# Converted row tiles by a second transfer, a later memory load and an opening in four pieces

**Profiler page.** One profiled execution on the slowest core, in us unless ns is written; L12 is line 12 of the kernel. 1 busy time (PEld: TensorE's weight loads), 2 busy tenths in 40 slices (PEclk: granted clock), 3 DMA queues, 4 the chain that ended last, 5 costly groups with the idle time before them and its releaser, 6 DMA issues.

```text
span 297.2 us, 4368 instructions; the slowest of 8 cores (294.9 to 297.2 us)
## 1 busy us (share of the span) xinstructions
PE 280.3 (94%) x1630; PEld 245.8 (83%) x1630; DVE 238.9 (80%) x323; ACT 226.6 (76%) x361; POOL 23.0 (8%) x50
## 2 busy tenths in 40 slices
PE   4489999999999999999999999999999999999991
PEld 4489899888897799899888889868888888888880
DVE  0546878899978999878987775959999989998913
ACT  2588999997969998659855755659999678977700
POOL 3000314231001200010000000020000000000001
PEclk9959999999999999999999999999999999999998
DMA  6999995434979999997899498999999999999202
GB/s 125 311 329 335 333 323 151 141 143 141 225 272 308 302 374 320 326 321 246 262 345 311 119 286 312 302 329 327 351 321 254 336 350 325 337 343 338 114 0 71
DMA packets 13974, 79.94 MB, mean 269 GB/s; under 512 B 1664, under 2 KB 2048, under 8 KB 6656
## 3 DMA queue, kind: packets, MB, share of 16 engines
q1 hardware_dynamic: 13952, 79.65, 82.4%
HBM read 79.12 MB, written 0.52 MB: 268 GB/s over the span
## 4 chain that ended last, share of the span: by engine, by line
PE 68%; DVE 8%; ACT 4%; issue 2%; POOL 0%; POOLq 0%; DVEq 0%; ACTq 0%
PE ps L1181 22%; PE ps L1183 22%; PE ps L1182 22%; DVE low L889 4%; PE ps L1344 3%; ACT high L582 1%; DVE low L887 1%; DVE memT_lo L962 1%; DVE res L984 1%; ACT junk L660 0%; ACT L776 0%; ACT sq_junk L564 0%; DVE mix L1080 0%; DVE kd_lo L969 0%; ACT state L768 0%
## 5 line engine op out<-in xcount | busy, mean ns | idle before, releaser
L889 DVE SCALAR_TENSOR_TENSOR low<-raw,cols,high 128x512 fp32r<-128x512 f32 (+3 forms) x80 | 71.7, 959 | 6.4 <-ACT high L582 6.3
L887 DVE TENSOR_TENSOR low<-raw,high 128x1024 fp32r<-128x1024 f32 x56 | 66.6, 1228 | 4.8 <-ACT high L580 4.5
L1181 PE MATMUL ps<-high,actT_hi 128*128 128x512 f32 (+1 forms) x184 | 70.1, 381 | 0.2 <-DVE low L889 0.2
L1182 PE MATMUL ps<-high,actT_lo 128*128 128x512 f32 (+1 forms) x184 | 69.2, 376 | 0.0
L582 ACT ACTIVATE high<-raw,cols 128x512 fp32r<-128x512 f32 (+3 forms) x80 | 64.9, 884 | 3.9 <-PE ps L1183 2.9
L580 ACT ACTIVATE high<-raw 128x1024 fp32r<-128x1024 f32 x56 | 56.4, 1051 | 11.3 <-DMA raw<-in_weights 10.9
L1183 PE MATMUL ps<-low,actT_hi 128*128 128x512 f32 (+1 forms) x144 | 54.4, 377 | 0.0
L1181 PEld LDWEIGHTS ps<-high,actT_hi 128*128 128x128 f32 x184 | 34.6, 188 | 7.1 <-issue 0.6
L1182 PEld LDWEIGHTS ps<-high,actT_lo 128*128 128x128 f32 x184 | 34.6, 188 | 5.9
L1183 PEld LDWEIGHTS ps<-low,actT_hi 128*128 128x128 f32 x144 | 27.1, 188 | 5.1
L889 DVE SCALAR_TENSOR_TENSOR low_extra<-raw_extra,cols,high 128x1024 fp32r<-128x1024 f32 (+1 forms) x20 | 22.3, 1177 | 0.3 <-ACT high L582 0.3
(11 more groups left out here) (209 smaller groups left out, 566.0 us busy)
## 6 DMA issues: line engine op xcount, KB each, us to landing
raw<-in_weights SPq DMA_DIRECT2D x46, 1024.0 KB, 10.4
raw_extra<-in_weights SPq DMA_DIRECT2D x10, 1024.0 KB, 10.7
raw<-in_x_tiles SPq DMA_DIRECT2D x14, 512.0 KB, 17.4
raw_extra<-in_w_ffn_c SPq DMA_DIRECT2D x4, 768.0 KB, 12.1
raw<-in_w_ffn_c SPq DMA_DIRECT2D x4, 768.0 KB, 13.3
wka_raw<-in_w_ka SPq DMA_DIRECT2D x2, 544.0 KB, 8.6
mem_raw<-in_mem SPq DMA_DIRECT2D x1, 1024.0 KB, 19.7
memT_raw<-in_mem_t SPq DMA_DIRECT2D x1, 1024.0 KB, 20.4
```

Of the source, the lines that this page charges most:

```text
L887: ins = nc.vector.tensor_tensor(lo_of(s)[:, cs], raw_of(s)[:, cs], hi, ALU.subtract)
L889: ins = nc.vector.scalar_tensor_tensor(out=lo_of(s)[:, cs], in0=raw_of(s)[:, cs], scalar=g, in1=hi, op0=ALU.mult, op1=ALU.subtract)
L1181: nc.tensor.matmul(dst, fh, mh, start=first, stop=False, skip_group_check=True)
L1182: nc.tensor.matmul(dst, fl, mh, start=False, stop=False, skip_group_check=True)
```

**Old kernel.**

| what | value |
|---|---|
| median of the timed runs | 298.03 us |
| profiled execution | 298.93 us |
| span of the slowest core (the eight: 294.9 to 297.2) | 297.2 us |
| TensorE matmuls busy | 280.3 us (94%) |
| VectorE busy | 238.9 us (80%) |
| ScalarE busy | 226.6 us (76%) |
| GpSimd busy | 23.0 us (8%) |
| bytes moved, mean rate | 79.94 MB, 269 GB/s |

**Computes.**

```python
def reference(x, mem, ...):
    h = rmsnorm(x, norm_mix_pre) @ w_in            # q, k, v, g, a, u, sv
    gla_out = gla_mixer(q, k, v, g, a, ...)        # recurrence over chunks of 64 rows:
    #   loga = log_sigmoid(a @ w_gate_up + b_gate) / 16
    #   S_c = exp(sum loga) * S_(c-1) + (k * exp(cum_end - cum))^T v ;  o = q^T S_c
    sg_out = spatial_gating_mixer(u, sv, ...)      # u * (masked W_s @ layernorm(sv) + b)
    x = x + rmsnorm(concat(gla_out, sg_out) @ w_out, norm_mix_post)
    x = x + rmsnorm(memory_cross_attention(rmsnorm(x), rmsnorm(mem), w_xq, w_xkv, w_xo), ...)
    x = x + rmsnorm(swiglu_ffn(rmsnorm(x), w_ffn_gu, w_ffn_down), norm_ffn_post)
    return x
```

**Patch.**

- The high part of the rows half of each of the seven x slabs is no longer a ScalarE copy: GpSimd issues a second transfer of the same rows from DRAM, float32 into the float32r buffer, once the plain one has landed. VectorE's subtraction stays.
- The queue issues the q slab before memT and mem, and both of these behind all x tiles (mem was issued behind tile 4, memT behind tile 5). ScalarE's squares of mem move from steps 4 and 5 to steps 7 and 8.
- The opening comes in four pieces of 2 x (128 + 272) columns, each with two 128-column parts of the own tile and their two parts of wka, packed on the host; cols stands ahead of the first piece. The tile, wka and cols are used from that buffer, and the regions are placed so that they start at multiples of 128 bytes.
- The first x tile's columns are loaded and split in two halves.
- The layer norm's vectors come as one plain load instead of two broadcasting ones, and ahead of TensorE's first work stand 6 matmuls on constants instead of 10.

```diff
+            first = NCOLS + PIECE
+            sp.dma_start(open_raw[:, 0:first], opening[0:P * first].rearrange("(p n) -> p n", n=first)).then_inc(
+                open_landed[0], 16)
+            for n in range(1, PIECES):
+                a = NCOLS + n * PIECE
+                o = P * a
+                sp.dma_start(open_raw[:, a:a + PIECE], opening[o:o + P * PIECE].rearrange("(p n) -> p n", n=PIECE)).then_inc(
+                    open_landed[n], 16)
+            sp.dma_start(raw_of(0)[:, 0:D // 2], x_tiles[0, 0, :, 0:D // 2]).then_inc(first_landed, 16)
+            sp.dma_start(raw_of(0)[:, D // 2:D], x_tiles[0, 0, :, D // 2:D]).then_inc(slab_landed[0], 16)
             sp.dma_start(res[:, :], x_own).then_inc(own_landed, 16)
             slab(1)
...
             for s in range(2, NPRE):
                 slab(s)
                 rows(s - 1)
-                if s == 4:
-                    sp.dma_start(mem_raw[:, :, :], mem.rearrange("(t p) d -> p t d", p=P)).then_inc(mem_landed, 16)
-                elif s == 5:
-                    sp.dma_start(memT_raw[:, :, :], mem_t.rearrange("p (k n) -> p k n", k=KT)).then_inc(memT_landed, 16)
             rows(NPRE - 1)
+            slab(NR)
+            sp.dma_start(memT_raw[:, :, :], mem_t.rearrange("p (k n) -> p k n", k=KT)).then_inc(memT_landed, 16)
+            sp.dma_start(mem_raw[:, :, :], mem.rearrange("(t p) d -> p t d", p=P)).then_inc(mem_landed, 16)
...
+            def rounded_rows(s):
+
+                pool.wait_ge(rows_landed[s], 16)
+                if s >= NH:
+                    pool.wait_ge(slab_used, s - NH + 1)
+                pool.dma_start(hi_of(s)[:, D:2 * D], x_tiles[s, 1]).then_inc(rounded_landed[s], 16)
+
+            rounded_rows(0)
+            rounded_rows(1)
             for i in range(1, TILES):
+                if i + 1 < NPRE:
+                    rounded_rows(i + 1)
                 total(i)
...
+            for n in range(PIECES):
+                act.wait_ge(open_landed[n], 16)
+                nc.scalar.activation(actT_hi[:, 2 * n:2 * n + 2, :], open_x(n), ACT.Copy).then_inc(own_hi_ready, 1)
+                for k in range(2 * n, 2 * n + 2):
+                    nc.scalar.activation(wka_hi[:, k, :], open_wka(k), ACT.Copy,
                                          scale=col["mix"][:, k:k + 1]).then_inc(wka_hi_ready, 1)
 
-            split_to(0)
+            act.wait_ge(first_landed, 16)
+            nc.scalar.activation(hi_of(0)[:, 0:D // 2], raw_of(0)[:, 0:D // 2], ACT.Copy).then_inc(first_hi, 1)
+            act.wait_ge(slab_landed[0], 16)
+            nc.scalar.activation(hi_of(0)[:, D // 2:D], raw_of(0)[:, D // 2:D], ACT.Copy).then_inc(xT_hi_ready, 1)
+            next_slab[0] = 1
             square_tile(0)
             rstd_log(0)
             rstd_exp(0)
+            read_ka(0)
             split_to(1)
-            read_ka(0)
...
-                if OUTER <= i < NPRE:
-                    split_half(i - 3, 1, x_hi_ready)
...
             def rows_lo(s):
-                split_half(s, 1, x_hi_ready, s + 1, x_lo_ready)
+                dve.wait_ge(rows_landed[s], 16)
+                split_half(s, 1, rounded_landed[s], 16, x_lo_ready)
...
             pe.wait_ge(consts_done, 1)
-            for _ in range(10):
+            for _ in range(6):
                 nc.tensor.matmul(ps[:, 7, KW:KW + P], later[:, :], ident[:, :], start=True, stop=True)
```

More of the change, by code:

```diff
@@ L44 @@
 EXTRA = 4
+VECTORS = [("mem", 8), ("mix", 8), ("x", 8), ("ffn", 8), ("onorm", HEADS), ("bsp", HEADS)]
+NCOLS = sum(w for _, w in VECTORS)
+PIECES = 4
+PIECE = 2 * (P + KA)
 ORDER = [("x", 7), ("q", 1), ("v", 2), ("sv", 2), ("u", 2), ("g", 2), ("K0", 2), ("wo", 4), ("K1", 2),
@@ L80, in width, with build @@
     return 2 * HC if SLABS[s][0] == "C" else SW
-def build(nc, x_tiles, x_own, x_own_t, mem, mem_t, w_ka, columns, weights, w_ffn_c, w_gate, sg_ln_g, sg_ln_b,
+def build(nc, x_tiles, x_own, opening, mem, mem_t, weights, w_ffn_c, w_gate, ln_vectors,
           w_spatial, norm_mix_post, norm_x_post, norm_ffn_post, out):
@@ L94, in build @@
     QUARTERS = 4
-    MEM_NORM, MEM_TURN = range(4, 4 + MT), range(6, 6 + KT // 2)
+    MEM_NORM, MEM_TURN = range(7, 7 + MT), range(6, 6 + KT // 2)
     SQUARED_AHEAD = (1, 2, 3, TILES - 1)
@@ L126, in build @@
         high = sbuf("high", [P, NH, SW], F32R)
[L129 to L134, removed]
+        region(256 - NCOLS * 4)
+        cols_at = region(NCOLS * 4)
+        early = region(32 * K)
+        assert early == cols_at + NCOLS * 4
+        open_raw = place("open_raw", [P, NCOLS + PIECES * PIECE], F32, cols_at)
+        cols = open_raw
+        wka_lo = place("wka_lo", [P, KT, KA], F32R, early + PIECES * PIECE * 4)
+        wka_hi = place("wka_hi", [P, KT, KA], F32R, early + PIECES * PIECE * 4 + KT * KA * 4)
+        kxT_hi = place("kxT_hi", [P, KT, KW], F32R, early)
+        kxT_lo = place("kxT_lo", [P, KT, KW], F32R, early + KT * KW * 4)
         keyT_hi = place("keyT_hi", [P, KT, MT * P], F32R, early)
@@ L142, in build @@
         low_extra = place("low_extra", [P, EXTRA, SW], F32R, early)
-        actT_at = region(4 * K)
-        actT_raw = place("actT_raw", [P, KT, P], F32, actT_at)
-        actT_lo = place("actT_lo", [P, KT, P], F32R, actT_at)
+        actT_lo = sbuf("actT_lo", [P, KT, P], F32R)
         actT_hi = sbuf("actT_hi", [P, KT, P], F32R)
@@ L200, in build @@
         oqT = sbuf("oqT", [P, 2, P])
-        ln_rows = place("ln_rows", [P, 2, VW], F32, late)
+        ln_rows = place("ln_rows", [P, 2, VW], F32, late + 4 * K)
         ident = sbuf("ident", [P, P])
@@ L213, in build @@
         decay = sbuf("decay", [P, 4])
-        VECTORS = [("mem", KT), ("mix", KT), ("x", KT), ("ffn", KT), ("onorm", HEADS), ("bsp", HEADS)]
-        cols = sbuf("cols", [P, sum(w for _, w in VECTORS)])
         col, o = {}, 0
@@ L268, in build @@
         slab_landed = [sem(f"slab_landed{i}") for i in range(NR + EXTRA)]
-        xT_hi_ready, xT_lo_ready, x_hi_ready, x_lo_ready = (sem("xT_hi_ready"), sem("xT_lo_ready"),
-                                                             sem("x_hi_ready"), sem("x_lo_ready"))
+        xT_hi_ready, xT_lo_ready, x_lo_ready = sem("xT_hi_ready"), sem("xT_lo_ready"), sem("x_lo_ready")
         hi_ready, lo_ready, slab_used = sem("hi_ready"), sem("lo_ready"), sem("slab_used")
-        cols_landed, own_landed = sem("cols_landed"), sem("own_landed")
-        ownT_landed = [sem(f"ownT_landed{h}") for h in range(2)]
-        wka_landed = [sem(f"wka_landed{h}") for h in range(2)]
+        own_landed = sem("own_landed")
+        open_landed = [sem(f"open_landed{n}") for n in range(PIECES)]
+        first_landed, first_hi, first_lo = sem("first_landed"), sem("first_hi"), sem("first_lo")
         rows_landed = [sem(f"rows_landed{s}") for s in range(NPRE)]
+        rounded_landed = [sem(f"rounded_landed{s}") for s in range(NPRE)]
         mem_landed, memT_landed, gate_landed, ws_landed = sem("mem_landed"), sem("memT_landed"), sem("gate_landed"), sem("ws_landed")
@@ L312, in build, with open_x, open_wka @@
         act_own, dve_own, pool_own = sem("act_own"), sem("dve_own"), sem("pool_own")
+        def open_x(n):
+            o = NCOLS + n * PIECE
+            return open_raw[:, o:o + 2 * P].rearrange("p (k m) -> p k m", m=P)
+        def open_wka(k):
+            o = NCOLS + k // 2 * PIECE + 2 * P + k % 2 * KA
+            return open_raw[:, o:o + KA]
         def hi_of(s):
@@ L423, in _ @@
                 rows(s - 1)
-                if s == 4:
-                    sp.dma_start(mem_raw[:, :, :], mem.rearrange("(t p) d -> p t d", p=P)).then_inc(mem_landed, 16)
-                elif s == 5:
-                    sp.dma_start(memT_raw[:, :, :], mem_t.rearrange("p (k n) -> p k n", k=KT)).then_inc(memT_landed, 16)
             rows(NPRE - 1)
+            slab(NR)
+            sp.dma_start(memT_raw[:, :, :], mem_t.rearrange("p (k n) -> p k n", k=KT)).then_inc(memT_landed, 16)
+            sp.dma_start(mem_raw[:, :, :], mem.rearrange("(t p) d -> p t d", p=P)).then_inc(mem_landed, 16)
             sp.dma_start(wsT[:, :, :], w_spatial).then_inc(ws_landed, 16)
             for s in range(NR, len(SLABS)):
-                slab(s)
-                if SLABS[s] == ("u", 0):
+                if s > NR:
+                    slab(s)
+                if SLABS[s] == ("sv", 0):
                     sp.wait_ge(mem_squared, MT)
-                    sp.dma_start(ln_rows[:, 0, :], sg_ln_g.broadcast_to([P, VW])).then_inc(ln_landed, 16)
-                    sp.dma_start(ln_rows[:, 1, :], sg_ln_b.broadcast_to([P, VW])).then_inc(ln_landed, 16)
+                    sp.dma_start(ln_rows[:, :, :], ln_vectors.rearrange("p (k n) -> p k n", n=VW)).then_inc(
+                        ln_landed, 16)
                 elif SLABS[s] == ("wo", 0):
@@ L519, in total @@
                                        in1=row_gates[0:1, (i - 1) % 2, :], op=ALU.add).then_inc(total_ready, 1)
+            def rounded_rows(s):
[5 more added lines that the diff above has]
```

(71 more changed lines are left out.)

**Forecast.** TensorE was taken as the bound, save in the opening, bound by arrival and splitting. 298.0 - 2.2 (opening) - 0.8 (clock) + 0.8 (late fourth tile) = 295.8 us, range 293.0 to 298.3.

**Effect.** Run time went up by 1.2%.

The change makes the kernel slower: 1.0124 times the time before, 95% interval 1.0106 to 1.0142. The median of all nine runs is 302.75 us against 297.91 us before.

What follows compares the result with a forecast made beforehand.

Steps and rivals of the forecast that it cites:

- The term for the second reads: Early x tiles: 3.7 MB of second reads, about 11 us of transfer at share 1.00; fourth tile could land late, 0.8 us lost.
- the rival: Early tiles: converting transfers and their GpSimd issue slow plain ones by a third, tiles 1 to 2 us late, 301 us; no chance given.
- a payment: Early transfers: the memory's 2 MB leave the stretch of the second reads and pay part of their cost; no separate size.
- 2.2 us off the path: Opening, up to the first tile's keys: four pieces save about 0.9 us, 0.5 + 0.6 us, and a few tenths.
- 0.8 us of clock: Opening, TensorE's first 24 matmuls: 5.4 us where full clock needs 2.9; at most a third of these 2.5 us gained.
- the 3.0 in the sum: Opening: the forecast's two gains, 2.2 us off the path and 0.8 us by the clock.
- ScalarE's seven copies buy little: About 22 to 73 us: ScalarE loses seven row copies, 7.3 us, but TensorE does not wait for it, so little gain.

**Why the prediction was wrong.**

The forecast was 295.8 us, faster; measured was 1.24% slower, 301.4 us.

**The main cause.** The change reads 3.67 MB a second time, in a stretch in which the transfers are already at a share of 1.00. With those reads taken out and all else of the change kept, the kernel took 297.46 us, 0.9994 times the time before; with them it is 1.0124. Without them core 0's transfers go down to a share of 0.63 from 30 to 40 us; with them they stay full from there to 60 us (1.03 to 1.05). memT, the transposed memory, then takes 17.3 us to land where it takes 10.1 without them, ScalarE waits up to 4.9 us for it in step 7, the last tile's, and by ScalarE's copies of the keys this step takes 9.8 us in the place of 6.0. Plain second reads into buffers that nothing uses took the kernel to 300.49 and 299.86 us, some 3 us over the time before on that chip. So the bytes alone do harm, and by these two runs the greater part of it; on the median core their part is smaller (the memory's row, which ends the mixer, comes 0.9 us later than without second reads, and 2.9 us later with the converting ones).

**The term for the second reads was mis-sized, and looked for in the wrong place.** The prediction priced them rightly at about 11 us of transfer (3.7 MB at 331 GB/s; the profile has 3.6% of 301.0 us, 10.8 us), but booked only 0.8 us of that, for the fourth tile. They cost 3.9 us of the kernel's time. It judged by when the tiles are wanted. The tiles did come late too (see the rival below), but the greatest wait was for memT, which the same change had put behind them, and beside which GpSimd still issued second reads (at 42.4 and 46.5 us on core 0). That the memory's 2 MB left the early stretch was counted as a payment. It isn't one: they are still wanted by step 7, as is the q slab. With the second reads kept, the memory at its old place gave 1.0135 (the rows late), between the tiles and q 1.0203 (the q slab late), behind q 1.0124 (memT late).

**The opening: right up to the first x tile's keys, wrong from there.** Forecast was 2.2 us off the path, and 0.8 us of clock. TensorE began the keys of the first x tile 2.3 us earlier in the changed kernel (13.2 against 15.5 us, the median over the cores) and 2.6 us earlier in the kernel with the opening alone. The sum then took this as a gain of the whole kernel. With the opening alone 1.9 us were left at the keys of the next tile, before which TensorE stood 1.5 us for that tile's low part on core 1 (0.8 us before), and 1.1 us from the fifth tile on. Of this 0.7 us more went when ScalarE's squares of the memory came into steps 7 and 8, where ScalarE was then busy for 10.00 of 10 us. The opening alone took 297.24 us, 0.9993 times before, so that 0.2 us was left of the 3.0 in the sum. With the squares put back one run took 296.12 us, and the stretch from the last keys to the memory's row was 48.7 us again in the place of 49.4.

**The clock's 0.8 us was read from a core that is not typical.** The granted clock of 0.56 from 15 to 20 us was core 0's; five of the eight cores had 1.00 there before. In the changed kernel core 0 had 0.96 in that stretch, but core 1, at 1.00 before, had 0.61 from 9 to 15 us and 0.78 from 15 to 20. No run shows a gain by the clock in the kernel's time.

**That ScalarE's seven copies buy little was right.** TensorE was already issuing nearly all the time there. From the keys of tile 4 to those of tile 7 it takes 21.7 to 21.8 us before, and 21.6 to 21.7 us on the four cores of the changed kernel that no late tile held up. Their 7.3 us were paid for with transfers, which were the scarcer good.

**The rival in the prediction came near.** It said that the converting transfers slow the plain ones, that each early tile comes 1 to 2 us late, and gave 301 us. Its picture was right in part. Against the same kernel without second reads, TensorE began the keys of the last three tiles 1.3 us later on the median core and up to 4.1 us later on core 5, where it had also waited 1.9 us for GpSimd's sum of the first row. On core 1, the slowest, the columns of the fifth x tile kept ScalarE waiting for 2.6 us, and the granted clock was 0.83 from 30 to 40 us. The rest, the wait for memT, was not in it, and that its time of 301 us was met is in part luck. The profile before already showed the transfers' share at 1.00 from 15 to 30 us, and the range should have reached past 301 us, where it ended at 298.3 us.

On the pages. The Trainium skill, page "Trainium Kernel Development and Optimization", section Key Constraints, says that transfers issued by SP, ScalarE and GpSimd run on the same 16 engines and interleave, and that issuing from several saves only issue time. The traces agree: with GpSimd's queue added, the eight cores moved 320 to 336 GB/s from 40 to 50 us, no more than the 319 to 341 of the kernel before from 15 to 40 us, and the landing of memT went from 10.1 to 17.3 us. The Trainium skill, page "DMA: Bandwidth & Descriptors", section SWDGE vs HWDGE vs iDMA, says that a transfer that casts can only be issued by GpSimd, and that a write into float32r from float32 always casts; no run here could show that.

What stays open: how the harm beyond that of the plain bytes splits between the conversion itself, VectorE's wait for it and GpSimd's order; why four cores need 1 us or more longer behind the mixer (on core 4 TensorE waits 1.2 us for VectorE in the attention, which it did not before); and, in the opening, how the loss of the lead splits between ScalarE's new order and the arrival of the tiles.

**What to carry to other kernels.**

Before a copy of an engine is replaced by a second read, look at the transfers' share in that stretch, and set the added transfer time against the room that is left before the next items are wanted. Here 10.8 us were added where the share without them was near 1.00 until 30 us and at 0.63 for the next 10, and each of the three orders that were tried only chose who paid: memT, the tiles' rows or the q slab. And a gain at the first step of a pipeline counts only as far as the next resource lets it: mark the same event in each step of both traces, and see where the distance shrinks. Take the mark on the engine that is the bound, as a mark on another engine also moves with that engine's own order.

**What the runs showed that I had not expected.**

- The converting transfers took about an eighth more of the transfer engines' time than plain ones of the same bytes: 3.5 to 3.7% of the span in three kernels (10.6 to 11.0 us) against 3.2% in one (9.6 us), for 3.67 MB.
- Behind a wait for a landing the granted clock was lower too; what that cost was not measured apart. In the changed kernel's step 7 the granted clock of core 1 was 0.91 from 50 to 60 us and 0.92 in the next 10 us, where the kernel before had 1.00 in both; and where the q slab was late, core 0 had 0.76 from 60 to 70 us.
- TensorE's clock fell in the opening after the change too, on core 1 from 10.4 to 17.0 us, though its gaps there were 1.6 us and under: matmuls then stood 0.23 us apart, and 0.12 us behind it. The same core was at 1.00 in this stretch before, and its keys of the first x tile, now begun 1.2 us earlier (13.85 against 15.08 us), ended no earlier (their last matmul starts at 18.22 us against 18.07).
